# The second part of a hybrid encoder kernel made feature-major with unsplit fp32 weights, and its conditioning chunks moved to another DMA queue

### What is the reference?

```python
D_MODEL, SEQ, DEPTH, HEAD_DIM, N_HEADS = 1024, 512, 2, 64, 16
FFN_HIDDEN = 2816
def modulate(h, shift, scale): return h * (1 + scale) + shift
def short_conv_mixer(h, w_in, conv_w, w_out):
    b_gate, c_gate, u = jnp.split(h @ w_in, 3, axis=-1)
    z = centred_depthwise_conv_width_3(c_gate * u, conv_w)
    return (b_gate * z) @ w_out
def swiglu_ffn(h, w_in, w_out):
    g, u = jnp.split(h @ w_in, 2, axis=-1)
    return (jax.nn.silu(g) * u) @ w_out
cond = jax.nn.silu(c)
for i in range(DEPTH):
    sh1, sc1, g1, sh2, sc2, g2 = jnp.split((cond @ ada_w[i] + ada_b[i])[:, None, :], 6, axis=-1)
    h = modulate(rms_norm(x, norm_mix_g[i]), sh1, sc1)
    # layer 0: three groups of dilated sliding-window attention (own q, k, v each), mixed by
    # their softmax denominators, then @ w_o; layer 1: short_conv_mixer
    y = mixer[i](h)
    x = x + g1 * y
    x = x + g2 * swiglu_ffn(modulate(rms_norm(x, norm_ffn_g[i]), sh2, sc2), ffn_w_in[i], ffn_w_out[i])
return rms_norm(x, final_g)
```

### What does the change do?

In the second part the features become the rows of each result: the tokens move through TensorE, and each 64 columns of a slab are the weights that are loaded. Its slabs are used as whole fp32, without ScalarE's and VectorE's splitting; gates, gains and shifts are then scalars of a partition, and no transposes are left there. Slabs live in 7 buffers, and 13 more as the first part's memory comes free, the first six after the last tile but one. Most of the four slabs of the attention output's product is done in the last slots. Chunks 16 to 20 are asked for by SyncE's queue in one go, and the later ones by ScalarE's queue at the end of a slot. In the first part the tokens are laid out by class, so that keys and queries are read contiguously, and the transposed probabilities use two banks in turn.

```diff
-RING, RING_MORE = 6, 5
-HI1, HI2 = 3, 2
+RING, MORE = 7, 13
+HI = 2
...
 
+LAST_KEYS = QKV_TILES - 1
+MORE_TIMES = (LAST_KEYS,) * 6 + (SLOTS - 1,) * 2 + (SLOTS - 0.3,) * 2 + (SLOTS,) * 3
+assert len(MORE_TIMES) == MORE
...
+def chunks_in(slot):
+
+    return [c for c in range(HEAD_CHUNKS + ARING, len(CHUNKS)) if max(0, int(chunk_time(c))) == slot]
...
+        FREED = ((tile_done, LAST_KEYS),) * 6 + ((y_done, len(MIXES)),) * 2 + ((pv_done, QUARTERS),) * 2 + (
+            (mod_ready, JOBS * KT),) * 3
...
-                while c < HEAD_CHUNKS + chunks_before(n):
-                    load_chunk(c)
-                    c += 1
+                if n == RING - 1:
+                    for c in range(HEAD_CHUNKS, HEAD_CHUNKS + ARING):
+                        load_chunk(c)
                 load_slab(n)
-                if n == WO + 2:
+                if n == WO + 1:
                     sp.wait_ge(qk_ready, QUARTERS * QK_QUARTER)
-                    sp.dma_start(x[:, :], xown).then_inc(xown_in, 16)
+                    sp.dma_start(x[:, :, :], xown).then_inc(xown_in, 16)
...
+                for c in chunks_in(j):
+                    act.wait_ge(mod_ready, ADA_BEFORE[c] + 1)
+                    act.dma_start(ada(c), adaw[CHUNKS[c]]).then_inc(ada_in[ADA_SLOT[c]], 16)
...
+            def square(i):
+
+                for g in range(GROUPS_OF[i]):
+                    act.wait_ge(x_upd, BEFORE[i] + g + 1)
+                    ks = slice(group(i, g).start, group(i, g).stop)
+                    nc.scalar.activation(squares[:, ks, COLS[i]], x[:, ks, COLS[i]], ACT.Square).then_inc(sq_ready, 1)
+                act.wait_ge(ssq_ready, i + 1)
+                nc.scalar.activation(std[:, COLS[i]], ps[:, NORM_BANK, COLS[i]], ACT.Sqrt, bias=eps[:, 0:1],
+                                     scale=1.0 / D).then_inc(std_ready, 1)
...
+            def residual(i, g, bank):
+
+                cols = COLS[i]
+                m = cols.stop - cols.start
+                for c, k in enumerate(group(i, g)):
+                    last = nc.vector.scalar_tensor_tensor(out=x[:, k, cols], in0=ps[:, bank, c * m:c * m + m],
+                                                          scalar=modv[:, GATES[i] + k:GATES[i] + k + 1],
+                                                          in1=x[:, k, cols], op0=ALU.mult, op1=ALU.add)
+                last.then_inc(x_upd, 1)
+
...
+            def norm(i):
+
+                cols = COLS[i]
+                m = cols.stop - cols.start
+                dve.wait_ge(x_upd, BEFORE[i] + GROUPS_OF[i])
+                g = aff if i < 3 else gain
+                halves = (slice(0, 4), slice(4, 8))
+                for k in halves:
+                    last = nc.vector.tensor_tensor(scaled[:, k, cols], x[:, k, cols], by_k(g, KT * (i + 1), k, m), ALU.mult)
+                link(last)
+                dve.wait_ge(std_ready, i + 1)
+                link(nc.vector.reciprocal(rstd[:, cols], std[:, cols]))
+                for k in halves:
+                    r = rstd[:, cols].unsqueeze(1).broadcast_to([P, 4, m])
+                    if i == 3:
+                        nc.vector.tensor_tensor(h[:, k, cols], scaled[:, k, cols], r, ALU.mult).then_inc(fin_ready, 1)
+                        continue
+                    link(nc.vector.tensor_tensor(h[:, k, cols], scaled[:, k, cols], r, ALU.mult))
+                    nc.vector.tensor_tensor(h[:, k, cols], h[:, k, cols], by_k(modv, SHIFTS[i], k, m),
+                                            ALU.add).then_inc(h_ready, 1)
+
+            def gated(layer, first):
+
+                cols = COLS[1 + 2 * layer]
+                m = cols.stop - cols.start
+                for i in range(PAIRS):
+                    n, c = first + 2 * i + 1, layer * PAIRS + i
+                    dve.wait_ge(tile_done, last_tile(n))
+                    dve.wait_ge(gate_ready, c + 1)
+                    nc.vector.tensor_tensor(hid[:, 2 * i:2 * i + 2, cols], gate[:, c % 2, :, cols],
+                                            ps[:, column_bank(n, first), 0:2 * m].rearrange("p (a m) -> p a m", a=2),
...
+            def clear(bank, n):
+
+                for b in (0, 1):
+                    nc.tensor.matmul(ps[half(b), bank, 0:n], zeros[:, :], cosT[:, 0:n], start=True, stop=False)
+
+            def output(n, ks):
+
+                bank = column_bank(n, WO)
+                weights(n)
+                if ks.start == 0:
+                    clear(bank, 2 * T)
+                for blk in (0, 1):
+                    for k in ks:
+                        for b in (0, 1):
+                            w = slice(k * QF + blk * P + b * DH, k * QF + blk * P + b * DH + DH)
+                            last = nc.tensor.matmul(ps[half(b), bank, blk * T:blk * T + T], raw(n, w), o_all[:, k, ALL_T],
+                                                    start=False, stop=(blk == 1 and k == KT - 1))
+                return last
 
...
-            def product(n, parts, rows, ready=None, per=1, between=None):
-
-                f = FILL_OF[n]
-                col = FILLS[f].index(n) * QF
+            def column(n, src, cols, bank, ready=None, per=1, read=None):
+
                 weights(n)
-                if col == 0 and f >= FILL_BANKS:
-                    pe.wait_ge(*fill_read[f - FILL_BANKS])
-                m = rows.stop
-                for k in range(KT):
-                    if between is not None and k == KT // 2:
-                        between()
-                    if ready is not None and k % per == 0:
-                        pe.wait_ge(ready[0], ready[1] + k // per + 1)
-                    w = slice(k * QF, k * QF + QF)
-                    if rows is NARROW:
-                        last = nc.tensor.matmul(ps[half(k % 2), f % FILL_BANKS, col:col + QF], parts[:, k, 0:m],
-                                                raw(n, w), start=(k < 2), stop=(k >= KT - 2))
-                    else:
-                        last = three(ps[rows, f % FILL_BANKS, col:col + QF], parts[:, k, 0:m], parts[:, k, m:2 * m],
-                                     hi(n, w), lo(n, w), k == 0, k == KT - 1)
+                if read is not None:
+                    pe.wait_ge(*read)
+                m = cols.stop - cols.start
+                for blk in (0, 1):
+                    for k in range(KT):
+                        if blk == 0 and ready is not None and k % per == 0:
+                            pe.wait_ge(ready[0], ready[1] + k // per + 1)
+                        for b in (0, 1):
+                            w = slice(k * QF + blk * P + b * DH, k * QF + blk * P + b * DH + DH)
+                            last = nc.tensor.matmul(ps[half(b), bank, blk * m:blk * m + m], raw(n, w), src[:, k, cols],
```

More of the change, by code:

```diff
@@ L117 @@
 SPLIT_SLABS = (("K", 1), ("K", 2))
-SPLITS = [n for n in range(CONV_OUT) if n >= QKV_SLABS or STREAM[n][:2] in SPLIT_SLABS]
+SPLITS = [n for n in range(QKV_SLABS) if STREAM[n][:2] in SPLIT_SLABS]
 SPLIT_NO = {n: i for i, n in enumerate(SPLITS)}
[L120 to L129, removed]
+COLUMN_BANKS = 4
 DOWN_BANK = 4
@@ L261, in hi_buffers @@
     for i, n in enumerate(SPLITS):
[L262 removed]
+        slot = slots[n] = i % HI
         before[n] = last.get(slot)
@@ L550, in ada, with by_class, group, column_bank @@
             return raw1[:, HEAD_SLOTS[slot], a * D:a * D + D]
[L552 to L559, removed]
+        def by_class(t, m):
+            return t.rearrange("p (r m) -> p r m", m=m)
         def split(n):
             return n in SPLIT_NO
[L565 to L572, removed]
         def half(i):
             return slice(DH * i, DH * i + DH)
-        def cols_of(i):
-            return slice(HALF * i, HALF * i + HALF)
+        def group(i, g):
+            n = KT // GROUPS_OF[i]
+            return range(n * g, n * g + n)
+        def column_bank(n, first):
+            return (n - first) % COLUMN_BANKS
         ALL = slice(0, SLAB)
-        WIDE, NARROW = slice(0, T), slice(0, OWN)
+        FREED = ((tile_done, LAST_KEYS),) * 6 + ((y_done, len(MIXES)),) * 2 + ((pv_done, QUARTERS),) * 2 + (
+            (mod_ready, JOBS * KT),) * 3
         block = ctx.enter_context(nc.Block())
@@ L642, in highs @@
             def highs(upto):
-                for n in range(highs_done[0], min(upto + 1, CONV_OUT)):
+                for n in range(highs_done[0], upto + 1):
                     highs_done[0] = n + 1
@@ new lines, in gates @@
+            def gates(layer, first):
+                for i in range(PAIRS):
+                    n, c = first + 2 * i, layer * PAIRS + i
+                    act.wait_ge(tile_done, last_tile(n))
+                    if c >= 2:
+                        act.wait_ge(hid_ready, c - 1)
+                    cols = COLS[1 + 2 * layer]
+                    m = cols.stop - cols.start
+                    nc.scalar.activation(gate[:, c % 2, :, cols],
+                                         ps[:, column_bank(n, first), 0:2 * m].rearrange("p (a m) -> p a m", a=2),
```

(169 more changed lines are left out.)

508 lines of the change are left out of this document (113 added, 395 removed).

### Where does the old version spend its time?

One profiled execution on the slowest core, in us unless ns is written; L12 is line 12 of the kernel. 1 busy time (PEld: TensorE's weight loads), 2 busy tenths in 40 slices (PEclk: granted clock), 3 DMA queues, 4 the chain that ended last, 5 costly groups with the idle time before them and its releaser, 6 DMA issues.

```text
span 604.4 us, 11007 instructions; the slowest of 8 cores (587.1 to 604.4 us)
## 1 busy us (share of the span) xinstructions
PE 506.4 (84%) x4640; PEld 409.9 (68%) x4640; DVE 401.6 (66%) x642; ACT 220.8 (37%) x357; POOL 0.2 (0%) x4
## 2 busy tenths in 40 slices
PE   2318499799979999888997869999998998799862
PEld 1117388788867888677966869999756986466310
DVE  0896769679868678797534587888896894322103
ACT  3251121332022312212115546766884651233201
POOL 0000000000000000000000000000000000000000
PEclk9858799999998888878888798999999999799998
DMA  8999998988999779975799677999999999999991
GB/s 234 346 337 315 343 333 278 295 291 277 308 339 351 257 236 336 320 238 185 272 322 342 249 226 283 327 336 346 345 339 343 324 335 345 331 349 345 337 338 60
DMA packets 33483, 183.03 MB, mean 303 GB/s; under 512 B 4184, under 2 KB 4440, under 8 KB 17818
## 3 DMA queue, kind: packets, MB, share of 16 engines
q1 hardware_dynamic: 33434, 182.33, 90.1%
HBM read 182.05 MB, written 0.26 MB: 302 GB/s over the span
## 4 chain that ended last, share of the span: by engine, by line
PE 67%; DVE 12%; DMA 11%; issue 5%; ACT 3%; SPq 1%; DVEq 0%; ACTq 0%
PE ps L1252 11%; PE ps L1253 11%; PE ps L1254 11%; PE ps L1349 8%; DMA ada_ring<-adaw 6%; PE ps L1282 5%; DMA w_raw<-wstream 5%; PE ps L1224 4%; PE ps L1240 3%; PE ps L1275 3%; PE ps L1293 2%; DVE w_lo L886 2%; DVE w_raw L894 2%; DVE ada_ring L894 2%; PE ps L1184 2%
## 5 line engine op out<-in xcount | busy, mean ns | idle before, releaser
L894 DVE CUSTOM_DVE_ANT_0 ada_ring<-ada_ring,cond,ada_bias 128x1024 f32<-128x1024 f32 x88 | 109.9, 1281 | 45.1 <-DMA ada_ring<-adaw 44.5
L886 DVE TENSOR_TENSOR w_lo<-w_raw,w_hi 128x2048 fp32r<-128x2048 f32 x25 | 57.0, 2288 | 22.1 <-ACT w_hi L653 22.0
L1252 PE MATMUL ps<-h_hi,w_hi 128*128 128x512 f32 x128 | 54.9, 429 | 1.1 <-DVE rope_b L949 1.1
L1252 PE MATMUL ps<-w_hi,act_parts 128*66 128x256 f32 x184 | 52.9, 287 | 3.3 <-DVE act_parts L1058 1.8
L1275 PE MATMUL ps<-h_near,w_raw 128*64 128x68 f32 x768 | 29.4, 240 | 30.1 <-DMA w_raw<-wstream 17.2
L1253 PE MATMUL ps<-h_hi,w_lo 128*128 128x512 f32 x128 | 53.2, 415 | 0.0
L1254 PE MATMUL ps<-h_lo,w_hi 128*128 128x512 f32 x128 | 53.1, 415 | 0.0
L653 ACT CAST w_hi<-w_raw 128x2048 fp32r<-128x2048 f32 x25 | 47.4, 1909 | 14.5 <-DMA w_raw<-wstream 14.5
L1253 PE MATMUL ps<-w_hi,act_parts 128*66 128x256 f32 x184 | 52.5, 285 | 0.0
L1275 PEld LDWEIGHTS ps<-h_near,w_raw 128*64 128x64 f32 x768 | 27.2, 151 | 33.8 <-issue 24.9
L1254 PE MATMUL ps<-w_lo,act_parts 128*66 128x256 f32 x176 | 49.5, 281 | 0.0
(11 more groups left out here) (144 smaller groups left out, 951.6 us busy)
## 6 DMA issues: line engine op xcount, KB each, us to landing
w_raw<-wstream SPq DMA_DIRECT2D x78, 1024.0 KB, 11.3
ada_ring<-adaw SPq DMA_DIRECT2D x88, 512.0 KB, 9.5
w_raw_more<-wstream SPq DMA_DIRECT2D x44, 1024.0 KB, 12.7
w_raw<-adaw SPq DMA_DIRECT2D x8, 512.0 KB, 17.8
x_all<-xT SPq DMA_DIRECT2D x4, 512.0 KB, 9.8
cond<-cb SPq DMA_DIRECT2D x1, 512.0 KB, 3.6
x_own<-xown SPq DMA_DIRECT2D x1, 264.0 KB
cos<-rope SPq DMA_DIRECT2D x1, 256.0 KB
```

The costliest lines, as they stand in the source:

```text
L886: nc.vector.tensor_tensor(lo(n, ALL), raw(n, ALL), hi(n, ALL).bitcast(F32), ALU.subtract).then_inc(lo_ready, 1)
L894: nc.vector.tensor_tensor_reduce(ada(c), ada(c), cond[:, :], 1.0, bias[:, m:m + 1], ALU.mult, ALU.add, modv[:, m:m + 1]).then_inc(mod_read ...
L1252: nc.tensor.matmul(out_, a_hi, b_hi, start=first, stop=False)
```

### What were the times without the change?

| | |
|---|---|
| time of the kernel, median of 2 runs | 612.72 us (612.4 to 613.03) |
| the profiled execution's own time | 606.17 us |
| its span on the slowest core (core 7) | 604.4 us |
| spans of the 8 cores | 587.1 to 604.4 us |
| granted TensorE clock, mean of cores 0 to 3 / core 7 | 0.938 to 0.946 / 0.906 |
| busy: TensorE, VectorE, ScalarE | 506.4, 401.6, 220.8 us |
| DMA | 183.03 MB, mean 303 GB/s |

### What happened to the run time?

The edit cost 6.4% of the run time.

The changed kernel is slower. Its median is 652.23 us (638.81 to 667.03, 11 runs) against 612.72 us for the kernel before (596.74 to 626.13, 10 runs), and the ratio to the kernel before is 1.0641, with a 95% interval of 1.0354 to 1.0929. The profiled execution took 639.22 us with a span of 637.3 us on core 3. In some executions of either kernel the cores of one die are granted a lower clock and take longer: the two medians contain such executions, the ratio leaves them out (637.93 to 639.22 us remain for the changed kernel), and because cores 6 and 7 were such cores in the profile before, the parts are compared on cores 0 to 3.

The account below looks back on a forecast made before the run. The prediction took the kernel as bound by its stream of weights from about 400 us on. Terms of -12, -5 and -3 us summed to -20 us, 593 us; it predicted 592 us, range 574 to 604.

Parts of the forecast that it names:

- TensorE should not become the limit: Second part's 86 slabs: 64 records of a slab take 2.3 us on TensorE, under the 3.05 us of its transfer.
- The strongest way to the other side: First part: ScalarE asks late for chunks, 0.5 us or so in each of 45 slots, giving 614 us; slower had chance 0.04.
- The seam: the -12 us: Between the two parts: DMA engines idle 12 us together; more buffers and no splitting take nearly all back, -12 us.
- Before the seam: -5 us: First part, 240 to 280 us: 8 us of DMA idle, of which the seventh buffer and second queue recover perhaps 5 us.
- Behind the last slab: -3 us: The 11.6 us to the span's end: shorter operations on 128 partitions replace token-major adds, low halves and gates, -3 us.

### Why was the prediction wrong?

A time of 592 us was forecast, 574 to 604, with 0.76 for faster. The measured ratio of 1.0641 lies on the other side.

**The main cause: TensorE's instructions cannot be had at the rate at which it now uses them.** The step that failed was that TensorE should not become the limit. It took 2.3 us for a slab from 184 records in 6.58 us of query tiles, and set that against 3.05 us for a slab's transfer. The work was sized well: 1.88 us for a slab at the full clock. What the sum put at nothing was the supply of instructions. A slab now has 64 matmul records and 64 weight loads, 128 instructions; the token-major products before had at most 24 of each. Beside the full stream of weights a block of 256 instructions came in about 7 us, which is 3.5 us for a slab, and TensorE stood still for 66 us in the second part; each of its longer pauses ended 0.8 to 1.6 us after a packet of instructions had landed. With the weights' traffic cut to a quarter and the instructions kept, the pauses nearly vanished and the second part took 183 us in place of 272 us on core 3. With the traffic full, half of these matmuls left out and the chunks on SyncE's queue, TensorE waited for weights again, and the second part took 235 to 238 us in place of 270 to 276 us. Of the 43 us that the span grew on cores 0 to 3, 31 lie between the last slab's arrival and the end, which took 12 us before and 41 to 45 us after.

The trace before held the warning, and I had read past it. The link of 184 records in 6.58 us that the 2.3 us were taken from does not end its tile; the chain goes on like this (core 7):

```profile
243.10 1.71 issue
244.81 0.51 PE ps L1275 x8
```

With the pause, the 192 records of three slabs take 8.8 us from 236.52 us on, 2.9 us for a slab and not 2.3, hardly less than the 3.05 us of its transfer. A packet of instructions lands at 243.25 us, 1.6 us before TensorE resumes, as in the changed kernel. The query tiles are 12 slabs scattered over the first part, with 6.4 us of "issue" before their matmuls in all; the new second part is 86 slabs in a row, where the pause becomes the rate. The products were sized by busy time only.

**The strongest way to the other side was real, and the smaller part.** It said that ScalarE asks for chunks only when it gets there, at 0.5 us in each of 45 slots, for 614 us. One buffer was free at 155.1 us, ScalarE asked for its next chunk at 160.0 us, and the chunk reached VectorE at 174.7 us: the asking was about 5 us late, and the transfer took 14.6 us. The first part took 12 us longer, half of what was allowed for. With the chunks on SyncE's queue again the first FFN product started at 348.3 us in place of 360.5 us (348.9 us in the kernel before), and the kernel took 629.96 us, a ratio of 1.0416.

**The seam: the -12 us were not gained.** They were to come from more buffers and the dropped splitting. The DMA engines are indeed full from 340 us on, where they had idled. But the stream did not end earlier: the last slab is in at 584 to 595 us on cores 0 to 3, against 575 to 579 us before. And TensorE, which had 18 slabs left on core 3 (441 and 704 records), was last in any case. So a second step failed: a hole closed at the seam was counted as an earlier end of the stream.

**Before the seam: -5 us was wrong.** It was to come from the seventh buffer and the second queue. From 260 to 300 us the DMA engines are busy for 0.59 to 0.63 of the time after the change, against 0.75 to 0.80 before. With the chunks on SyncE's queue this is 0.68 to 0.76, and the last slab is in at 576 to 583 us: better, and still no gain on the kernel before. What holds the stream back there was not tested. Without any pause of TensorE the changed kernel would end 8.5 us behind its last slab, an estimated 593 to 604 us, where the spans of these cores before were 587 to 591 us; so the gain would have been missed even then.

**Behind the last slab: -3 us was right.** This is the time from the start of the last slab's matmuls to the end of the span, to be cut by shorter operations. It is 11.6 us before on core 3 (575.51 to 587.1 us). After, the last slab's 64 records begin about 1.9 us before 630.72 us, and the span ends at 637.3 us: 8.5 us.

### What carries over to other kernels?

Count instructions for each byte that an engine must keep pace with, not only busy time: where the DMA engines are full, the instructions of a block of 256 have to last longer than the block takes to come (about 7 us here), or the engine stands still. In a profile this is idle time put down to "issue", after the same number of instructions each time, that ends just behind a packet of the instruction queue and is gone when the stream is over. When a rate is taken from one link of a chain, read on to the end of the tile, pauses included. A request for a transfer belongs on a queue that gets to it when the buffer is free; an engine's own queue asks as late as the engine is.

### What was not expected of the hardware?

- The arrival of instructions depends on the other traffic: the same matmuls came as 757 records in 40 us beside 332 GB/s of weights, and as 1,133 beside 115 GB/s.
- TensorE has a small reserve. On core 3, after it had waited for other engines, it made 331 records without a pause from 549.03 to 560.73 us, beside a DMA share of 0.75 (549 to 561 us). In the whole kernel the instructions delivered and not yet used stayed at or under about 510.
- fp32 matmuls with 128 columns of weights and 66 moving took 204 ns for a record, at a granted clock of 0.50; those of 64 columns, in pairs to the two halves of a result, took 29.3 ns for a record at 1.00. For one slab that is 6.5 against 1.9 us. The clock accounts for a factor of 2 of the 3.5. That the rest comes from the two halves being worked on side by side was not tested.
- With half the matmuls TensorE was granted a clock of 0.53 from 480 to 520 us (core 0), busy for 26.80 of 40 us, against 0.87 in the changed kernel (core 3), busy for 25.59 of 40 us. The two ran on different chips, and why stays open.
